# A hybrid decoder step: the third weight tile's low part moves from GpSimd to VectorE, and three column pieces move behind the sum of squares

**Profiler page.** The page is one execution under the profiler, slowest core; times in us unless marked ns, Lnnn a source line. Parts: engine busy times, 40 slices in busy tenths (PEclk is TensorE's granted clock), DMA queues, the critical chain, the costliest instruction groups (busy, mean ns, idle before and its releaser), DMA issues. The chain is left out here.

```text
span 6517.8 us, 109245 instructions
## 1 busy us (share of the span) xinstructions
PE 6224.3 (95%) x46455; PEld 5740.2 (88%) x46455; DVE 2750.5 (42%) x4165; ACT 1586.5 (24%) x1919; POOL 324.1 (5%) x250
## 2 busy tenths in 40 slices
PE   7999989999999899698999999999989999999998
PEld 7787879999999899698999999999978888888886
DVE  4566543223222232256744443111145555555554
ACT  3333322222222221221233333111121122112211
POOL 1010000000000000000023232000000000000000
PEclk9999999999999999899999999999999999999999
DMA  2111022222133323122233433333344444444442
GB/s 92 42 39 53 34 75 94 102 88 100 68 136 119 121 101 115 49 72 105 101 130 127 149 138 134 106 107 107 107 129 127 127 123 125 128 127 122 126 128 98
DMA packets 352490, 679.34 MB, mean 104 GB/s; under 512 B 220800, under 2 KB 227968, under 8 KB 311296
## 3 DMA queue, kind: packets, MB, share of 16 engines
q1 hardware_dynamic: 345200, 656.85, 30.7%
q10 hardware_dynamic: 7056, 19.00, 0.7%
HBM read 562.40 MB, written 113.37 MB: 104 GB/s over the span
## 5 line engine op out<-in xcount | busy, mean ns | idle before, releaser
L125 PE MATMUL ps<-hn_high,ah_uh 128*128 128x288 f32 x4096 | 1147.8, 296 | 23.2 <-DVE ah_ul L140 23.1
L126 PE MATMUL ps<-hn_low,ah_uh 128*128 128x288 f32 x4096 | 1140.5, 294 | 0.0
L2159 PE MATMUL ps<-va_vh,va_h_parts 128*128 128x512 f32 x2560 | 1007.2, 393 | 23.8 <-DVE va_h_parts L140 23.8
L2163 PE MATMUL ps<-va_vl,va_h_parts 128*128 128x512 f32 x2560 | 1015.4, 397 | 0.0
L129 PE MATMUL ps<-hn_high,ah_ul 128*128 128x288 f32 x4096 | 880.7, 296 | 0.0
L2161 PE MATMUL ps<-va_vh,va_h_parts 128*128 128x512 f32 x2048 | 814.4, 398 | 0.0
L125 PEld LDWEIGHTS ps<-hn_high,ah_uh 128*128 128x128 f32 x4096 | 771.1, 188 | 24.5 <-DVE ah_ul L140 23.4
L126 PEld LDWEIGHTS ps<-hn_low,ah_uh 128*128 128x128 f32 x4096 | 769.1, 188 | 0.0
L2231 DVE TENSOR_TENSOR va_y<-va_y,ps 128x512 f32<-128x512 f32 x640 | 440.5, 688 | 772.8 <-PE ps L2163 772.8
L140 DVE TENSOR_TENSOR ah_ul<-ah_u,ah_uh 128x2048 fp32r<-128x2048 f32 x128 | 293.5, 2293 | 1085.4 <-ACT ah_uh L1947 1077.2
L129 PEld LDWEIGHTS ps<-hn_high,ah_ul 128*128 128x128 f32 x4096 | 655.5, 188 | 0.0
(11 more groups left out here) (376 smaller groups left out, 10174.9 us busy)
## 6 DMA issues: line engine op xcount, KB each, us to landing
ah_u<-peer_u SPq DMA_DIRECT2D x128, 1024.0 KB, 5.0
va_v<-peer_v SPq DMA_DIRECT2D x256, 512.0 KB, 3.6
ret_w<-w_ret SPq DMA_DIRECT2D x48, 1024.0 KB, 4.9
h_kept<-ah_h SPq DMA_DIRECT2D x128, 288.0 KB, 2.1
gates<-ah_stage SPq DMA_DIRECT2D x12, 3072.0 KB, 9.7
va_h<-h_kept SPq DMA_DIRECT2D x128, 288.0 KB, 3.1
va_g<-gates SPq DMA_DIRECT2D x128, 288.0 KB, 3.9
rwkv_w<-w_rkv SPq DMA_DIRECT2D x24, 1024.0 KB, 4.8
```

The costliest lines, as they stand in the source:

```text
L125: pe.matmul(out[:, h, :], wh[:, c, :], ah[:, c, t], start=(c == 0), stop=False)
L126: pe.matmul(out[:, h, :], wh[:, c, :], al[:, c, t], start=False, stop=False)
L2159: done = pe.matmul(Z[bank], mine, high, start=(j == 0), stop=False)
L2163: done = pe.matmul(Z[bank], mine, lows, start=False, stop=(j == R - 1))
```

**Timings so far.**

| | before |
|---|---|
| median of 3 runs | 6522.78 us (6519.88 to 6525.54) |
| the profiled execution's own time | 6519.62 us |
| its span in the profile | 6517.8 us |
| TensorE matmuls busy | 6224.3 us (95%) |
| VectorE busy | 2750.5 us (42%) |
| ScalarE busy | 1586.5 us (24%) |
| GpSimd busy | 324.1 us (5%) |

**Reference program.**

```python
z_a, q_b, k_b, v_b, g_b, g_merge = split(rmsnorm(x, norm1) @ w_in)
r, k, v, wl, al, gl = split(token_shift(z_a))
kk = heads(k * k_k)
kk = kk / maximum(sqrt(sum(kk * kk, axis=-1)), 1e-12)     # the sum of squares
k = k * (1.0 + (a - 1.0) * k_a)
y, s_new = rwkv7_scan(s0, r, decay, k, v, kk, a)          # the kernel works it in chunks of 64
bonus = sum(r * k * r_k, axis=-1) * v
```

**Modification.** In every pair after the first, the low part of the second tile of that pair's list (the tile that GpSimd finished at the end of the pair before) is made on VectorE in two halves: one after `dif`, ahead of the wait for ScalarE's `rkk`, one after `bb`, ahead of the wait for `exp`. GpSimd's operation is removed. Three pieces that stood behind `x`, `f4` and `e2` now stand behind `ss`.

```diff
-        after = {"w": 2, "a": 2, "g": 2, "ss": 5, "bon": 7, "x": 1, "f4": 1, "e2": 1, "sY": 1, "sU": 2, "sS": 8}
+        after = {"w": 2, "a": 2, "g": 2, "ss": 8, "bon": 7, "sY": 1, "sU": 2, "sS": 8}
...
                 if i < PAIRS - 1:
                     rows(i + 1)
-                    n = stream.first[i] + 4
-                    pool.wait_ge(split_h, n + 1)
-                    pool.tensor_tensor(wl[:, n % 2, :, :], raw[:, :, :], wh[:, n % 2, :, :].bitcast(F32), ALU.subtract)\
-                        .then_inc(split_l[n % 2], 1)
...
                 dve.scalar_tensor_tensor(out=dif[:, :], in0=rs[:, :], scalar=par[:, i, 7:8], in1=kf[:, :],
                                          op0=ALU.mult, op1=ALU.mult).then_inc(v_s.step("rp"), 1)
                 dve.drain()
+                if i:
+                    lows(stream.first[i] + 1, (0, 1))
                 dve.wait_ge(a_s.sem, a_s.of(i, "rkk"))
                 dve.tensor_tensor(kk[:, :], kk[:, :], rk[:, :], ALU.mult)
                 dve.drain()
                 dve.tensor_tensor(bb[:, :], kk[:, :], at[:, :], ALU.mult).then_inc(v_s.step("b"), 1)
                 dve.drain()
+                if i:
+                    lows(stream.first[i] + 1, (2, 3))
                 dve.wait_ge(a_s.sem, a_s.of(i, "exp"))
```

**Estimate beforehand.** TensorE was taken to bound the stage, with only its short waits winnable. About 5 us a pair gained less 3.4 returned leaves 1.6, some 11.5 us in all: 6511 us, range 6494 to 6532.

**Effect.** Run time stayed within half a per cent, down by 0.23%.

The changed kernel takes 6507.27 us (median; 6504.56 to 6510.61) against 6521.65 us measured beside it. The ratio is 0.9977, interval 0.9969 to 0.9986, which is 9 to 20 us less. The profiled execution's span went from 6517.8 to 6503.9 us, TensorE's busy time from 6224.3 to 6215.2 us, GpSimd's from 324.1 to 291.5 us.

The account below looks back on a forecast made before the run.

Parts of the forecast that it names:

- What bounds the stage: TensorE, busy throughout apart from a few short waits in each of eight channel pairs; only those can be won or lost.
- GpSimd's operation holds VectorE: At the sum of squares, a 64-element VectorE subtraction took 4.58 us, ending with POOL's 5.06 us low part.
- The gain of about 5 us a pair: At the sum of squares: 2.6 for `ksq`, 1.3 for `dif`, 1.2 for faster matmuls; 35 us over seven pairs.
- faster matmuls after the wait for `ksq`: The 2.26 us matmul after that wait should lose about 1 us of its length; 1.2 in the sum.
- What is given back: Later low part and load delay `tok`, moved pieces expose waits: about 3.4 us of the 5 a pair returned.
- perhaps 0.3 us elsewhere: Pieces taken from `x`, `f4` and `e2` expose perhaps 0.3 us a pair at places other than `kf`.
- The `tok` term: TensorE waits behind ScalarE's cast, held by the late load, for the first `tok` copies: about 1.5 to 2 us.
- about 0.8 us each: Length given to each of the three pieces moved behind the sum of squares to cover `dif`.
- Which half gives the gain: Moved pieces: 1.3 us a pair at `dif`, less 0.8 at `kf` and 0.3 elsewhere; both parts together leave 1.6.

Follow-up runs that it names:

- e2: Not a run in this text: a step of the kernel's code, behind which one of the three moved pieces stood before the change.

**Why the prediction was right in its time, and which of its steps missed.**

The forecast was 6511 us, 11.8 us below the time before; measured were 6507.27 us, 14.4 us below.

**What bounds the stage.** TensorE was said to be busy but for short waits, so that only these could be won or lost. That left out that the work itself has a price that depends on its place and on the clock, below.

**GpSimd's operation holds VectorE.** This held. A subtraction of 64 elements on VectorE took 4.58 us beside GpSimd's 5.06 us operation and 0.22 us without it; with an operation of the same size on unrelated tiles in GpSimd's place it took 3.62 us again and the kernel 6532.01 us. The Trainium skill, "SBUF — State Buffer", section "SBUF: two separate sides", says that the two engines share one pair of ports, which a GpSimd operation that reads SBUF, or a VectorE operation with two inputs there, holds for its whole length, whichever starts first, while the other is blocked; the traces agree, and show it as well in the new place, where VectorE's low half took 2.27 us beside a 1.56 us product on GpSimd and its first half 1.22 us alone.

**The gain of about 5 us a pair.** The waits for `ksq` (17.9 us) and `dif` (10.4 us) vanished, 4.0 us a pair against the 3.9 forecast. The forecast also gave each pair 1.2 us (about 1 us in its reasoning) for faster matmuls after the wait for `ksq`. Its total is near, its form was not: the kernel before has five stretches of 3.4 us at the lower clock in its eight pairs, four at a wait for `ksq` and one behind a wait for `dif`, each worth about 1.5 us of matmul time, and the changed kernel has none. In the four they cost no time of their own, as the wait for `dif` was shorter by as much (0.8 to 1.0 us there, 2.3 us in pairs at full clock). What was to be won there is thus one thing, the time in which TensorE had nothing else to do before `dif`, and the three pieces fill it.

**What is given back.** Forecast were up to 1 us a pair at the second tile's start, 1.5 to 2 us for the `tok` copies behind the late load, 0.8 us at the first step of the inverse, which waits for VectorE's `kf` behind `x`, and perhaps 0.3 us elsewhere. Measured in waits: 1.0 us a pair for the low part, 1.1 us for `tok` (0.84 to 1.04 us in six pairs, 2.26 us in one whose load took 6.14 us instead of about 4.8), 1.0 us at `kf`. The `tok` term was too large. With no low part made at all for this tile, the first two waits vanished and the kernel took 6488.28 us, so the chain from the low part over the load and the cast to `tok` is shown.

**The step that failed** is "perhaps 0.3 us elsewhere", with "about 0.8 us each" for a piece wherever it stands. Taking the pieces from `f4` and `e2` exposed no wait. A piece took 1.11 us at `f4`, 0.98 us at `x`, 0.80 us at `e2` and 0.80 us in a row behind the sum of squares, so that moving the three saved 0.5 us a pair, about 4 us in all.

**Which half gives the gain** was also forecast the wrong way round. By the forecast's terms the pieces were worth 1.3 - 0.8 - 0.3 = 0.2 us a pair and the low part the rest of the 1.6 us. With the pieces moved alone, GpSimd's operation kept, the kernel took 6513.47 us against 6523.85 measured beside it, which is 10.4 us less. With the low part moved alone it took 6524.83 us: what VectorE's freedom gave came back as 18.4 us of waits for `tok` and 5.7 us for the bonus product, with five stretches of low clock behind the waits for `tok`. That the total came out within 3 us is in part luck, the errors of the halves being of opposite sign.

**The main cause**, then: most of the measured gain is that of the moved pieces, 10.4 us when moved alone, and about 15 us on top of the moved low part (ratio 1.0000 without them, 0.9977 with them). At `f4` and `e2` they had cost TensorE 1.9 us a pair, and at `x` nothing; behind the sum of squares they fill the time in which it waited for `dif` (from the sum of squares to the bonus 7.5 us with five pieces and with eight, in the pairs at full clock). Moving the low part takes away a larger cost, the 17.9 us wait for `ksq`, and returns most or all of it, because it frees the weight buffer later (in one pair the next load started 15.4 instead of 4.5 us after the subtraction that GpSimd used to hold). That it adds something on top of the pieces is the difference between 0.9982 and 0.9977, whose intervals overlap, and is not shown by the times. The terms of both parts together, -28.3 + 14.7 + 8.0 of waits, about -4 for the pieces' places and about -7.5 for five stretches of low clock, make -17 us. In the two traces the time mixing ended 16.6 us earlier (914.3 instead of 930.9 us), and the measured gain of the whole is 9 to 20 us.

**What to carry to other kernels.**

When an operation of VectorE takes many times its usual length, look at what GpSimd runs at that moment before looking at its data. When work is moved to free an engine, ask what its end releases: here a low part that ended later held the only load buffer, and the time came back two engines further on. Filler work belongs where a wait stands: three pieces cost nothing in the time before `dif`, and 1.9 us at two places where TensorE had no wait for them to cover. And read a wait together with the clock before it: the wait for `dif` looked like 1.3 us a pair on average, because in four pairs slow matmuls took up about 1.5 of its 2.3 us.

**What the runs showed that was not expected.**

A filler of six matmuls cost 1.11 us at one place between small matmuls, 0.80 us at another and 0.80 us in a row; at `x`, where a wait stood, it cost nothing (from the last `x` matmul's start to the next step it was 1.86 us with it, 462.90 to 464.76, and 1.87 us without, 463.83 to 465.70).

The length of a wait did not decide whether the granted clock fell to 0.50. It fell after all seven waits of 2.26 to 2.43 us for the low part in the kernel with the unrelated operation on GpSimd, after five of seven of 2.29 to 3.95 us for `tok` with the low part moved alone, and at three of seven of 2.52 to 2.58 us for `ksq` with the pieces moved alone; it stayed at 1.00 after the changed kernel's one wait of 2.26 us. That the changed kernel has no such stretch goes with its waits, all but that one of 1.6 us or less in its pairs; no run shows that this is the reason.
